# Down projections of a decoder layer: load order, order of two PSUM seeds, target bank of the seventh half product

### What is the reference?

```python
# SEQ 256, D_MODEL 1024, D_FF 2816, float32
def swiglu(x, w_gu, w_down):
    gate, up = jnp.split(x @ w_gu, 2, axis=-1)
    return (jax.nn.silu(gate) * up) @ w_down      # the down projection

    for i in range(DEPTH):                        # DEPTH 1
        h = h + 0.5 * swiglu(rmsnorm(h, ffn1_norm[i]), ffn1_w_gu[i], ffn1_w_down[i])
        h = h + hybrid_mixer(rmsnorm(h, mix_norm[i]), w_in[i], w_gk_up[i], b_gk[i],
                             gla_out_norm[i], w_out[i], rel_bias)
        h = h + 0.5 * swiglu(rmsnorm(h, ffn2_norm[i]), ffn2_w_gu[i], ffn2_w_down[i])
        ple_gate = jax.nn.sigmoid(rmsnorm(h, ple_norm[i]) @ w_ple_gate[i])
        h = h + ple_gate * (p[i] @ w_ple_proj[i])
    return rmsnorm(h, final_norm)
```

### Which lines change?

SyncE issues the load of the next stage's first unit (W_in's unit 40, or unit 96) once item 7's low part is made, ahead of items 12 and 13; item 12's load no longer waits for item 9's split. ScalarE copies the two seeds of product 4 ahead of the high part of item 10, before behind it. The seventh half product adds into the accumulator of the first column half in place of `bank_b`, and VectorE no longer waits for it before it adds `bank_b` to h. GpSimd issues the small bias row's store ahead of the last turn of an activation block, before behind it.

```diff
--- before.py
+++ after.py
@@ -539,6 +539,19 @@
                     sp.dma_start(dst[:, r, :], wv[:, c0 + r.start:c0 + r.stop, col:col + N]
                                  ).then_inc(raw_in[slot], 16)
 
+            def win_unit(i, wait=True):
+
+                b, kh = WIN_UNITS[i]
+                unit(w_in, CH * kh, WIN_BLOCKS[b][1], U_WIN + i, wait)
+
+            def first_next(f):
+
+                sp.wait_ge(lo_ready, U_DOWN[f] + DITEM["s", 3] + 1)
+                if f:
+                    unit(w_ple_proj, 0, 0, U_PROJ, False)
+                else:
+                    win_unit(0, False)
+
             def ffn(f):
                 U = U_GU[f]
                 if f:
@@ -600,9 +613,11 @@
                 down_n(1, 1, False)
                 sp.wait_ge(lo_ready, D0 + DITEM["n", 0, 3] + 1)
                 down_n(1, 0, False)
+                first_next(f)
                 sp.wait_ge(w_sums, 8 * f + 8)
-                down_n(1, 2)
-                down_n(1, 3)
+                down_n(1, 2, False)
+                sp.wait_ge(lo_ready, D0 + DITEM["n", 1, 0] + 1)
+                down_n(1, 3, False)
 
             xv = x.rearrange("(m p) d -> p m d", p=P)
 
@@ -640,18 +655,17 @@
             piece(6)
             pair_unit(0, 3)
             ffn(0)
-            for i, (b, kh) in enumerate(WIN_UNITS):
+            for i in range(1, len(WIN_UNITS)):
                 if i == 6:
                     sp.wait_ge(h_back, 128)
                 if i == 10:
                     sp.wait_ge(nat_back, 128)
-                unit(w_in, CH * kh, WIN_BLOCKS[b][1], U_WIN + i)
+                win_unit(i)
             for v, (n, kh) in enumerate([(0, 1), (1, 1), (0, 0), (1, 0)]):
                 unit(w_out, CH * kh, n * N, U_WOUT + v)
             sp.wait_ge(pr_back, 64 * MH // 2)
             ffn(1)
-            for n in range(2):
-                unit(w_ple_proj, 0, n * N, U_PROJ + n)
+            unit(w_ple_proj, 0, N, U_PROJ + 1)
             for i, (n, kh) in enumerate(GATE_UNITS):
                 unit(w_ple_gate, CH * kh, n * N, U_GATE + i)
 
@@ -739,9 +753,10 @@
             pool.dma_start(gout[:], bass.AP(tensor=gla_out_norm.tensor, offset=0, ap=[[0, P], [1, GDV]])).then_inc(small_in, 16)
 
             for b in range(NB):
+                if b == NB - 1:
+                    pool.wait_ge(bias_set, len(bucket_runs()) - BUCKETS // 2 + 2)
+                    pool.dma_start(row_dram, bias_row[:]).then_inc(row_out, 16)
                 act_turn(b)
-            pool.wait_ge(bias_set, len(bucket_runs()) - BUCKETS // 2 + 2)
-            pool.dma_start(row_dram, bias_row[:]).then_inc(row_out, 16)
             pool.wait_ge(row_out, 16)
             pool.dma_start(skew_dram, bass.AP(tensor=row_dram.tensor, offset=0,
                                               ap=[[0, P], [BIAS_W, MH], [1, BIAS_W]])).then_inc(skew_out, 16)
@@ -936,7 +951,8 @@
 
                 u = U_DOWN[f] + DITEM["s", j]
                 slot = u % RING
-                bank = [bank_a, bank_d, bank_b, bank_c, down_acc(f, 1, 0), down_acc(f, 1, 1), bank_b][j]
+                bank = [bank_a, bank_d, bank_b, bank_c, down_acc(f, 1, 0), down_acc(f, 1, 1),
+                        down_acc(f, 0, 0)][j]
 
                 def lhs(k):
                     if j in (0, 4, 5):
@@ -1459,7 +1475,7 @@
 
                         act_e.wait_ge(unit_done, D0 + DITEM["s", 2] + 1)
                         A(bank_c, bank_b, ACT.Copy).then_inc(down_seeded, 1)
-                    if d == 7:
+                    if d == 6:
 
                         act_e.wait_ge(acc_read, 2 * B_DOWN[f])
                         act_e.wait_ge(unit_done, D0 + DITEM["s", 3] + 1)
@@ -2025,7 +2041,6 @@
                         more_resid(f, 1, bank_d)
                         dve.wait_ge(down_seeded, 4 * f + 4)
                         more_resid(f, 1, bank_c)
-                        dve.wait_ge(unit_done, D0 + DITEM["s", 6] + 1)
                         more_resid(f, 0, bank_b)
                         resid(2 * f + 1, 0, 0.5)
                         h_squares(f)
```

### Where does the old version spend its time?

The page is one execution under the profiler, slowest core; times in us unless marked ns, Lnnn a source line. Parts: engine busy times, 40 slices in busy tenths (PEclk is TensorE's granted clock), DMA queues, the critical chain, the costliest instruction groups (busy, mean ns, idle before and its releaser), DMA issues.

```text
span 504.3 us, 6585 instructions
## 1 busy us (share of the span) xinstructions
PE 493.4 (98%) x2418; PEld 401.4 (80%) x2418; DVE 428.7 (85%) x525; ACT 313.9 (62%) x391; POOL 102.9 (20%) x191
## 2 busy tenths in 40 slices
PE   8999999999999989999999999999999999999994
PEld 5888888888888778887787888888888888878873
DVE  4899998879999966788986779898977999996965
ACT  4885564664657466777774564638565545773747
POOL 1303222224310202130321010222222441202200
PEclk9999999999999999999999999999999999999998
DMA  8979667987785797849365948883698778449702
GB/s 264 378 252 384 207 209 240 282 290 251 253 259 173 224 366 228 338 130 360 98 217 194 317 146 283 277 266 108 196 332 275 264 236 283 132 156 281 293 22 83
DMA packets 77295, 120.33 MB, mean 239 GB/s; under 512 B 6190, under 2 KB 44760, under 8 KB 77136
## 3 DMA queue, kind: packets, MB, share of 16 engines
q1 hardware_dynamic: 67776, 93.34, 55.7%
q0 software_dynamic: 9184, 26.25, 15.3%
q10 hardware_dynamic: 304, 0.33, 0.2%
HBM read 107.56 MB, written 13.91 MB: 241 GB/s over the span
## 4 chain that ended last, share of the span: by engine, by line
PE 70%; DVE 16%; DMA 6%; issue 4%; ACT 1%; POOL 1%; SPq 0%; DVEq 0%; ACTq 0%
PE acc L776 58%; PE turn L776 7%; DVE w_lo L1717 6%; PE side L776 4%; DMA act_dram<-act_sq 2%; DVE raw L1894 2%; DMA act_in<-act_dram 1%; DVE h L1899 1%; DVE a_loT L1799 1%; DMA raw<-in_ffn_w_gu 1%; DVE raw_d L1894 1%; DMA h_dram<-h_sq 1%; DVE sT_lo L1863 1%; POOL act_in L684 1%; PE turn L816 1%
## 5 line engine op out<-in xcount | busy, mean ns | idle before, releaser
L1717 DVE TENSOR_TENSOR w_lo<-raw,w_hi 128x2048 fp32r<-128x2048 f32 (+1 forms) x88 | 194.7, 2224 | 26.3 <-ACT w_hi L1313 26.0
L1313 ACT ACTIVATE w_hi<-raw 128x2048 fp32r<-128x2048 f32 (+1 forms) x88 | 163.2, 1865 | 61.7 <-PE acc L776 31.5
L776 PE MATMUL acc<-w_hi,hT_hi 128*128 128x512 f32 x432 | 169.9, 394 | 1.7 <-issue 1.3
L776 PE MATMUL acc<-w_hi,hT_lo 128*128 128x512 f32 x432 | 168.2, 390 | 0.0
L776 PE MATMUL acc<-w_lo,hT_hi 128*128 128x512 f32 x432 | 168.1, 390 | 0.0
L776 PEld LDWEIGHTS acc<-w_hi,hT_hi 128*128 128x128 f32 x432 | 81.0, 188 | 21.4 <-issue 3.7
L776 PEld LDWEIGHTS acc<-w_hi,hT_lo 128*128 128x128 f32 x432 | 81.1, 188 | 17.1
L776 PEld LDWEIGHTS acc<-w_lo,hT_hi 128*128 128x128 f32 x432 | 81.1, 188 | 16.5 <-DVE w_lo L2249 0.4
L684 POOL DMA_DIRECT2D act_in<-act_dram x92 | 50.1, 551 | 107.0 <-DMA act_dram<-act_sq 84.1
L776 PE MATMUL acc<-w_hi,a_hiT 128*128 128x512 f32 x128 | 50.1, 391 | 1.5 <-DVE w_lo L1717 1.5
L776 PE MATMUL acc<-w_lo,a_hiT 128*128 128x512 f32 x128 | 49.9, 390 | 0.0
(11 more groups left out here) (276 smaller groups left out, 645.8 us busy)
## 6 DMA issues: line engine op xcount, KB each, us to landing
raw<-in_ffn_w_gu SPq DMA_DIRECT2D x74, 512.0 KB, 5.4
raw<-in_ffn_w_down SPq DMA_DIRECT2D x32, 512.0 KB, 4.9
raw<-in_w_in SPq DMA_DIRECT2D x24, 512.0 KB, 7.4
act_dram<-act_sq POOLq DMA_DIRECT2D x23, 256.0 KB, 4.9
act_in<-act_dram POOLq DMA_DIRECT2D x92, 64.0 KB, 3.9
raw_s<-in_ffn_w_gu SPq DMA_DIRECT2D x8, 512.0 KB, 7.8
raw_d<-in_ffn_w_down SPq DMA_DIRECT2D x8, 512.0 KB, 6.8
raw<-in_w_out SPq DMA_DIRECT2D x8, 512.0 KB, 5.3
```

The costliest lines, as they stand in the source:

```text
L776: return nc.tensor.matmul(o, lhsT, rhs, start=start, stop=stop, skip_group_check=True)
L1313: A(hi, raw_of(v), ACT.Copy).then_inc(hi_ready, 1)
L1717: V.tensor_tensor(lo, raw_of(v), hi.bitcast(F32), ALU.subtract).then_inc(lo_ready, 1)
```

### How long did it take before?

| | |
|---|---|
| time, median of 3 runs | 506.9 us (506.44 to 507.04) |
| profiled execution, its own time | 506.1 us |
| its span | 504.3 us, 6585 instructions |
| TensorE busy | 493.4 us (98%) |
| VectorE busy | 428.7 us (85%) |
| ScalarE busy | 313.9 us (62%) |
| chain that ended last | PE 70%, DVE 16%, DMA 6%, issue 4% |

### What happened to the run time?

The edit hardly moved the run time (+0.47%).

| | before | after |
|---|---|---|
| time, median | 506.97 us (10 runs) | 508.89 us (10 runs) |
| ratio to before, 95% interval | | 1.0047 [1.0025, 1.0068] |
| profiled execution, its own time | 506.1 us | 508.33 us |
| its span | 504.3 us | 506.5 us |

The changed kernel is slower by 0.47%. The forecast was 509.0 us. The ratios leave out single executions that took far longer than the rest, such as one of 620.54 us of the kernel before.

A forecast was written before the change was run, and what follows sets the result against it. The prediction took TensorE, busy 98% of the span and held up by VectorE in both down projections, as the bound; 1.5 + 1.9 - 1.28 = 2.1 us longer gave 509.0 us, range 507.6 to 510.4 us.

The forecast's parts named there:

- VectorE paces TensorE in the down projections, so a later high part comes out at TensorE: Both down projections: VectorE runs without idle time from item 10's low part to item 11's; TensorE waits 0.64 and 0.87 us.
- Item 10's low part starts 1.5 us later in the first projection and 1.9 us in the second: Down projections: seeds wait for product 3's end, so item 10's high part ends late; VectorE loses 1.5 and 1.9 us.
- The seeds gain nothing from being early: Product 4 in the down projections: its seeds come earlier, but it never waited for them; no gain.
- The seventh product's new bank has no price: Down projections: adding the seventh product into the accumulator removes a wait that late VectorE did not feel, and no work.
- The early load closes the 1.28 us gap ahead of W_in: Start of W_in: its second unit's weights came late; loading the first unit early should close the gap, giving back 1.28 us.
- Unit 96 has slack, so its early load gives nothing: Unit 96, the other early load: it has slack, and no term in the sum.
- The sum held only the waits: Whole kernel: 1.5 + 1.9 us of VectorE delay less the 1.28 us gap ahead of W_in, 2.1 us longer.

### Why was the prediction right, and what it left out?

The measured outcome, 508.89 us against 506.97 us before (ratio 1.0047), has one main cause: with the two seed copies ahead of item 10's high part, ScalarE can't make that high part until product 3 has ended, VectorE stands idle for 1.37 and 1.75 us, and TensorE's waits for item 11's low part grow from 0.64 and 0.87 us to 1.87 and 2.48 us. Behind such a wait TensorE often, not always, runs for 3.4 us at half its clock, which costs 1.6 us more each time. With the seeds alone put back behind the high part, the kernel took 504.18 us, a ratio of 0.994 to the kernel before. With the seeds alone moved it took 510.04 us, a ratio of 1.0057.

Step by step:

- **VectorE paces TensorE in the down projections, so a later high part comes out at TensorE.** Right. A useless 1.75 us pass on VectorE, with the seeds in their old place and the rest as changed, gave waits of 1.85 and 2.46 us and 510.28 us: VectorE's lateness by itself does what the change did. It is not tied to one item. With the seeds ahead and item 11's low part made ahead of the adds to h, the wait moved to item 12 (1.34 and 2.08 us) and the kernel took 510.70 us.
- **Item 10's low part starts 1.5 us later in the first projection and 1.9 us in the second.** Right in size. Against the matmuls around it, it started 1.45 us later (158.52 less 157.87, and 0.80 us for the earlier start of the whole trace) and 1.83 us later (444.01 less 442.91, and 0.73 us). TensorE reached item 11 later by the same 1.45 and 1.83 us: 0.22 us of it came ahead of item 10, the rest ahead of item 11.
- **The seeds gain nothing from being early.** The traces agree: product 4 did not wait for them before or after.
- **The seventh product's new bank has no price.** It agrees: the kernel with that and the early loads took 504.18 us, the kernel with the early loads alone 503.80 us.
- **The early load closes the 1.28 us gap ahead of W_in.** Right: with the early loads alone the split of W_in's second unit started at 176.31 us instead of 179.32 us and the gap was gone. But the term can't be taken off in full every time: with the seeds alone moved and the loads as before, the gap was gone too in the one trace there is, because TensorE came 3.0 us later. The loads that GpSimd issues for the turned copy of h also landed sooner with the early loads alone, in 3.8 instead of 6.4 us. The Trainium skill, page "DMA: Bandwidth & Descriptors", section "Issuing engines are not separate DMA queues", says that transfers issued from different engines run on the same 16 DMA engines and interleave; the trace agrees.
- **Unit 96 has slack, so its early load gives nothing.** Missed, by 0.5 us. In the tail the traces of the changed kernel, of the one with the seeds put back, of the one with the early loads alone and of the one with the useless pass each gained 0.5 us: before, the last stage's second half began after a wait of 0.15 us and a slow restart behind it, and this wait is gone.
- **The sum held only the waits.** This is the step that was short. A wait of 2.48 us was followed by 3.4 us in which the granted clock was 0.5, which costs 1.6 us and stood in no term. It is not in every execution at the same place: in one trace it came behind the first projection's wait of 1.87 us, in two behind the second's of 2.46 to 2.48 us, and behind the waits of 0.65 and 0.87 us it did not come. The mean granted clock of an execution shows how often: 0.992 to 0.993 in the three traces with one stretch, 0.996 to 0.998 in the five with none. By that the ten executions of the changed kernel had none (one, 506.88 us), one (five, 508.33 to 508.90 us) or two (four, 509.83 to 510.09 us); the count of two is an estimate from the clock, as no trace has two.

So the total was met partly because things left out cancelled, and that it came within 0.1 us is luck. In the two profiled executions the second projection gave +3.44 us (1.83 us of wait, 1.6 us of half clock), the first nothing in sum, where its 1.45 us of longer waits and the closed gap offset each other, the tail -0.49 us, and the first microseconds of the program -0.80 us, which is put down to the execution and not to the change. For the medians an estimate from these traces is +1.9 us for the waits less the gap, +2.1 us for 1.3 half-clock stretches in the mean, and -0.5 us in the tail: +3.5 us, where +1.9 us was measured. The one execution without such a stretch was no slower than the median of the kernel before (506.88 and 506.97 us). So something else became shorter by about 1.6 us. That is of the size of what the early loads alone gave beyond their trace, 1.5 us (below); that it is the same thing isn't shown.

The two parts do not add up either. Against the kernel before on the same chip, the moved seeds alone cost 2.7 us and the early loads alone gave 3.6 us, yet both together cost 1.9 us. With the early loads in, the ratio went from 0.994 to 1.0047 by moving the seeds, 1.1%, and without them only to 1.0057, 0.6%. One reason is in the traces: a TensorE that comes later anyway hides the wait that the early load removes.

Open: the early loads alone made the median 3.6 us shorter (ratio 0.9945), while the two traces show a shift of 2.1 us. The kernel before spread over 505.1 to 509.3 us on that chip, with a median of 507.39 us, and its profiled execution, at 506.1 us, is 1.3 us below that. One trace with the old loads had a wait of 1.7 us for the turned second half of h, behind W_in's first units, that the profiled execution of the kernel before has not; whether such waits make up the rest wasn't shown.

### What carries over to other kernels?

When two engines feed a third in a chain, look for the last one in the chain that has no idle time, and price every reordering upstream by what it does to that one: copies that nobody waited for were put ahead of work that a saturated engine takes up at once. A change of several parts can hide a gain. Here the early load of the next stage's first weights was worth 0.5% by itself, and the seeds' new place took more than that back. And if a wait on TensorE grows, it can cost more than the wait: look at the granted clock of the stretch behind it, and at how the times of single executions group by their clock.

### What did the runs show of the hardware?

The half clock after such short waits was not expected. In the traces, idle times of 0.44 to 1.39 us at item 11, and of 1.66 and 2.08 us elsewhere, were followed by full-rate matmuls; one of 1.87 us was followed by a granted clock of 0.50 in one trace and of 1.00 in another, and the same holds for the two waits of 2.46 us. The low level lasted for eight or nine matmuls of 0.53 to 0.63 us, which then went back to 0.39 us each. Single executions show it too, without a trace: those of the changed kernel took 506.88 us at a mean granted clock of 0.997, 508.33 to 508.90 us at 0.993 and 509.83 to 510.09 us at 0.989 to 0.990, and those of the kernel with a late VectorE and the seeds in their old place grouped in the same way.
